# Odd mixer: level products on half the columns, retention's attention ahead of the states, value rows centred when turned

## The diff under test

1. Level products: for the levels 1 to 5, `u`, `dx` and `dxt` are formed only for the half of the columns that can change ("older" or "newer" half of each block of twice the level's size), 32 columns in place of 64. The additions on VectorE and the copies on ScalarE act on that half; GpSimd clears the stale half of `u` before each level.
2. Retention: `scores(0)` comes before the last level's products, `scores(2)` after them, `attend` after one more piece; its statistics and normalisation on VectorE come before the later state copies, its transposes before `from_state(3)`.
3. Value rows: `v` is turned by a matmul with a centring matrix (identity less 1/64 within a head) in place of a transpose, so that the recurrence's outputs have mean zero by head. The sum and the two subtractions on VectorE are gone; the squares are taken from PSUM, and the last steps are cut into halves.
4. Small things: low parts are formed in another order among VectorE's other steps; three small VectorE instructions move behind the first low parts; the up projections of rank 64 contract over 64 rows and the clearing of their tile is gone.

```diff
+    c["head_centre"] = (r == s) - (r // 64 == s // 64) / 64.0
...
+        halves = lambda t, lv: t.rearrange("p h (b q s) -> p h b q s", q=2, s=LEVELS[lv])
+        older, newer = (lambda t, lv: halves(t, lv)[:, :, :, 0, :]), (lambda t, lv: halves(t, lv)[:, :, :, 1, :])
+        packed = lambda b, lv: k.bank(b)[:, 0:HD * RC // 2].rearrange("p (h b s) -> p h b s", h=HD, s=LEVELS[lv])
...
 GpSimd
-            pool.memset(ups[:, :, :], 0.0).then_inc(s.zeroed, 1)
+            def clear(lv):
+                span = LEVELS[lv]
+                for a in range(TH):
+                    if lv > 1:
+                        pool.wait_ge(s.dxt_done, 2 * (lv - 2) + a + 1)
+                        stale = u[:, a, :, :].rearrange("p h (b q r s) -> p h b q r s", q=2, r=2, s=span // 2)[:, :, :, 1, 0, :]
+                    else:
+                        stale = newer(u[:, a, :, :], lv)
+                    pool.memset(stale, 0.0).then_inc(s.cleared, 1)
...
 TensorE
-                    each_unit(U[a], lambda h, c: off[rows[c], a, h, :], lambda h, c: xi[rows[c], a, h, :], s.u_done)
+                    each_unit(lambda h, c: packed(U[a], lv)[rows[c], h], lambda h, c: off[rows[c], a, h, :],
+                              lambda h, c: older(xi[rows[c], a, :, :], lv)[:, h], s.u_done)
...
-                    each_unit(DXT[a], lambda h, c: u[rows[c], a, h, :], lambda h, c: xt[rows[c], a, h, :], s.dxt_done)
+                    each_unit(lambda h, c: packed(DXT[a], lv)[rows[c], h], lambda h, c: u[rows[c], a, h, :],
+                              lambda h, c: newer(xt[rows[c], a, :, :], lv)[:, h], s.dxt_done)
...
-            turn(2, v, 0, s.turned)
+            turn_centred(2, v, 0, s.turned)
...
+                if lv == L - 1:
+                    scores(0)
                 level_x(lv)
...
+            scores(2)
...
+            pieces(1)
+            attend()
             pieces(32 - done[0])
-            scores(0)
...
-            scores(2)
...
-            attend()
+            turn_back(lambda a, i: xr[:, a, i, :], 0, s.o_turned)
             pe.wait_ge(s.state_ready, 3)
             from_state(3)
...
 ScalarE
-                    act.copy(u[:, a, :, :], units(k.bank(U[a]))).then_inc(s.u_kept, 1)
+                    act.wait_ge(s.cleared, 2 * (lv - 1) + a + 1)
+                    act.copy(older(u[:, a, :, :], lv), packed(U[a], lv)).then_inc(s.u_kept, 1)
...
-            act.activation(ysq_tile, yc, ACT.Square, scale=RC ** -0.5).then_inc(s.squared, 1)
+            act.wait_ge(s.z_done, 3)
+            for d in range(2):
+                act.activation(ysq[:, d, :, :], y2[:, d, :, :], ACT.Square, scale=RC ** -0.5).then_inc(s.squared, 1)
...
 VectorE
+            lo(2)
             mix(2, r, 0, 4, s.r_scaled, s.mixed)
-            lo(1)
...
-            lo(1)
             mix(3, v, 8, 4, s.v_scaled, s.mixed)
...
             dve.tensor_tensor(flat(bonus), k.bank(UP[4], 2), flat(v), ALU.mult).then_inc(s.bonus_kept, 1)
+            lo(1)
...
-            step(dve.tensor_reduce(sums[:, :, :], y2, AX.X, ALU.add))
-            for d in range(2):
-                ins = dve.scalar_tensor_tensor(out=by_head(yc)[:, d, :, :], in0=bc(sums[:, d, :], 2, RC), scalar=-1.0 / RC, in1=y2[:, d, :, :],
-                                               op0=ALU.mult, op1=ALU.add)
...
+            for a in range(TH):
+                dve.tensor_tensor(yc[:, a, :, :].rearrange("p (q d) t -> p d q t", d=2), y2[:, :, a * HP:(a + 1) * HP, :],
+                                  bc(rstd[:, :, a * HP:(a + 1) * HP], 3, RC), ALU.mult).then_inc(s.y_normal, 1)
+            for i in range(2):
+                y, at = k.h[:, 4 + 2 * i:6 + 2 * i, :], slice(2 * i, 2 * i + 2)
+                dve.wait_ge(s.y_turned, i + 1)
+                step(dve.tensor_tensor(y, tiles_of(5 + i), gate[:, at, :], ALU.mult))
+                step(dve.tensor_tensor(y, y, bonus[:, at, :], ALU.add))
```

More of the change, by code:

```diff
@@ L50 @@
 CONST_COLS = [
-    ("ident", P), ("ones", P), ("head_ones", P),
+    ("ident", P), ("ones", P), ("head_ones", P), ("head_centre", P),
     ("before", P), ("slots", CAP), ("earlier", E * E),
@@ L1068 @@
 ODD_SEMS = (
-    "ret_loaded", "ups_loaded", "rw_loaded", "zeroed", "low_scaled", "low_mixed", "low_ready", "up_done", "sig_kept", "a_kept", "root_kept", "g_kept", "k_scaled",
+    "ret_loaded", "ups_loaded", "rw_loaded", "cleared", "small_ready", "low_scaled", "low_mixed", "low_ready", "up_done", "sig_kept", "a_kept", "root_kept", "g_kept", "k_scaled",
     "r_scaled", "v_scaled", "mixed", "weighted_k", "squared_k", "key_log", "summed", "decay_exp", "bonus_ready", "bonus_kept",
@@ L1072 @@
     "dx_done", "dxt_done", "x_ready", "xt_ready", "decayed", "more_turned", "more_kept", "xa_done", "xa_kept", "d_done", "m_kept",
-    "q_done", "q_kept", "step_done", "state_ready", "y_done", "z_done", "centred", "squared", "var_ready", "var_log", "rooted", "y_normal",
+    "q_done", "q_kept", "step_done", "state_ready", "y_done", "z_done", "squared", "var_ready", "var_log", "rooted", "y_normal",
     "y_turned", "rq_kept", "rk_kept", "rv_kept", "rg_kept", "rot_done", "rot_read", "rotated", "scored", "p_ready", "o_done", "stats_ready",
@@ L1113, in odd_mixer @@
         stats, mean_var, ret_rstd = sb("stats", [P, TH, 4, 6]), sb("mean_var", [P, TH, 4, 2]), sb("ret_rstd", [P, TH, 4])
-        sums, rstd = sb("sums", [P, 2, HD]), sb("y_rstd", [P, 2 * HD])
+        rstd = sb("y_rstd", [P, 2, HD])
         by_token = lambda t, h: t.rearrange("p m t -> p (m t)").rearrange("p (a h d) -> p a h d", a=TH, h=h)
@@ L1118, in odd_mixer @@
         yc = by_token(k.h[:, 4:8, :], HD)
-        ysq_tile = by_token(sq_tile, HD)
+        ysq = sq_tile.rearrange("p m t -> p (m t)").rearrange("p (d g t) -> p d g t", d=2, t=RC)
         wc = lambda n: consts[:, RW_AT[n][0]:RW_AT[n][1]]
@@ L1125, in odd_mixer @@
         tiles = lambda n: out(n).rearrange("p (m t) -> p m t", t=T)
+        tiles_of = lambda b: k.bank(b).rearrange("p (m t) -> p m t", t=T)
         rows = [slice(0, RC), slice(RC, P)]
         units = lambda b, n=RC: b.rearrange("p (h t) -> p h t", t=n)
+        y2 = k.bank(2, 2).rearrange("p (d g t) -> p d g t", d=2, t=RC)
         UP = (4, 6, 4, 6, 4)
         U, DX, DXT, SIDE, INPUT, Y, QUERY = (4, 6), (4, 6), (5, 7), (5, 7), (4, 5, 6), 2, (4, 7)
+        halves = lambda t, lv: t.rearrange("p h (b q s) -> p h b q s", q=2, s=LEVELS[lv])
+        older, newer = (lambda t, lv: halves(t, lv)[:, :, :, 0, :]), (lambda t, lv: halves(t, lv)[:, :, :, 1, :])
+        packed = lambda b, lv: k.bank(b)[:, 0:HD * RC // 2].rearrange("p (h b s) -> p h b s", h=HD, s=LEVELS[lv])
         xa = lambda a, c, p, hd: aw[rows[c], a, hd * HP + p, 0, :]
@@ L1136, in _ @@
             sp.dma_start(ret_consts[:, :], g.ret_consts).then_inc(s.ret_loaded, 16)
-            sp.wait_ge(s.zeroed, 1)
             sp.dma_start(ups[0:64, 0, :], g.o_rw_w_up[0]).then_inc(s.ups_loaded, 16)
@@ L1145, in _ @@
         def _(pool):
-            pool.memset(ups[:, :, :], 0.0).then_inc(s.zeroed, 1)
+            def clear(lv):
[7 more added lines that the diff above has]
+                    pool.memset(stale, 0.0).then_inc(s.cleared, 1)
+            pool.wait_ge(s.up_done, 3)
+            clear(1)
             pool.wait_ge(s.rw_loaded, 16)
@@ L1153, in _ @@
                                        bc(bc(wc("levels")[:, lv * RC:(lv + 1) * RC], 1, HP), 1, 2), ALU.mult).then_inc(s.off_ready, 1)
+                if lv > 1:
+                    clear(lv)
         @block.tensor
@@ L1178, in extra @@
                 ins.then_inc(s.up_done, 1)
-            up = lambda i: lambda t: ups[:, i, t * P:(t + 1) * P]
+            up = lambda i, at=slice(0, P): lambda t: ups[at, i, t * P:(t + 1) * P]
             head = lambda t: k.c("head_ones")
@@ L1185, in turn, with turn_centred @@
                     ins = pe.transpose(k.bank(bank)[:, p * P:(p + 1) * P], src[:, p, a * P:(a + 1) * P], k.c("ident"))
+                ins.then_inc(sem, 1)
+            def turn_centred(bank, src, a, sem):
+                for p in range(HP):
+                    ins = pe.matmul(k.bank(bank)[:, p * P:(p + 1) * P], src[:, p, a * P:(a + 1) * P], k.c("head_centre"), start=True, stop=True)
                 ins.then_inc(sem, 1)
@@ L1197, in grams, with each_unit @@
                     ins.then_inc(s.gram_done, 1)
-            def each_unit(bank, lhsT, rhs, sem):
+            def each_unit(out, lhsT, rhs, sem):
                 for h in range(HD):
                     for c in range(2):
-                        ins = pe.matmul(k.bank(bank)[rows[c], h * RC:(h + 1) * RC], lhsT(h, c), rhs(h, c), start=True, stop=True)
+                        ins = pe.matmul(out(h, c), lhsT(h, c), rhs(h, c), start=True, stop=True)
                 ins.then_inc(sem, 1)
+            whole = lambda bank: lambda h, c: k.bank(bank)[rows[c], h * RC:(h + 1) * RC]
             def level_u(lv):
@@ L1216, in level_x @@
                     if lv < L - 1:
```

(110 more changed lines are left out.)

3 lines of the change are left out of this document (removed).

## The program it belongs to

```python
def odd_mixer(h, ...):
    p = h @ w_in                                   # 1024 x 3840
    r_q, r_k, r_v, r_g = split(p[..., :2048])      # retention: 4 heads of 128
    y_ret = head_layer_norm(retention(rotary(r_q), rotary(r_k), r_v)) * ret_norm_g * silu(r_g)
    p_rw = p_rw + (token_shift(p_rw) - p_rw) * mu  # RWKV-7: 8 heads of 64
    x_r, x_k, x_v, x_dl, x_al, x_gl = split(p_rw)
    decay = exp(-exp(-softplus(-(w0 + tanh(x_dl) @ w_up)) - 0.5))
    a = sigmoid(a0 + x_al @ a_up);  g_out = sigmoid(x_gl) @ g_up
    # recurrence, for each token:
    #   S = S (diag(w_t) - kk_t (kk_t * a_t)^T) + v_t k_t^T,   y_t = S r_t
    y_rw = head_layer_norm(y_rw) * ln_g + ln_b     # mean over the 64 entries of a head
    y_rw = (y_rw + bonus) * g_out
    return concatenate([y_ret, y_rw]) @ w_out
```

## Baseline

| what | before |
|---|---|
| median time | 1716.4 us |
| profiled execution | 1716.85 us, span 1715.1 us |
| PE busy | 1603.2 us (93%) |
| DVE busy | 1283.8 us (75%) |
| ACT busy | 1061.6 us (62%) |
| POOL busy | 25.8 us (2%) |
| mean granted clock | 0.97 |

### Its profile

How to read it: one execution, slowest core, us unless ns; L and a number is a source line. 1 busy time by engine, 2 the same in 40 slices (tenths; PEclk the granted TensorE clock), 3 DMA queues, 4 the chain that set the end, 5 groups by cost and what they waited for, 6 DMA issues and landing times.

```text
span 1715.1 us, 27952 instructions
## 1 busy us (share of the span) xinstructions
PE 1603.2 (93%) x10608; PEld 1405.0 (82%) x10608; DVE 1283.8 (75%) x1389; ACT 1061.6 (62%) x1217; POOL 25.8 (2%) x28
## 2 busy tenths in 40 slices
PE   5988799999689877899999999999999999999997
PEld 4868799999678776788888888888888888888886
DVE  5974554444676444699899899898898898898996
ACT  3634444444553212587778777777787777787785
POOL 0000000000001100000000000000000000000000
PEclk9999899999899997799999999999999999999999
DMA  6433345544431201999999999999999999999970
GB/s 206 143 132 113 120 175 197 186 167 164 161 128 51 100 2 59 393 394 382 321 376 371 323 374 375 323 370 368 333 371 347 347 378 339 355 372 344 356 277 26
DMA packets 193038, 442.41 MB, mean 258 GB/s; under 512 B 10416, under 2 KB 11840, under 8 KB 192960
## 3 DMA queue, kind: packets, MB, share of 16 engines
q1 hardware_dynamic: 192960, 441.33, 71.4%
HBM read 440.26 MB, written 1.05 MB: 257 GB/s over the span
## 4 chain that ended last, share of the span: by engine, by line
PE 59%; ACT 0%; DVE 0%; issue 0%; DVEq 0%
PE ps L1981 18%; PE ps L1983 18%; PE ps L1982 18%; PE ps L2131 2%; PE ps L2187 1%; PE ps L2212 1%; PE ps L1892 0%; PE ps L1876 0%; PE ps L1871 0%; PE ps L2140 0%; PE ps L2252 0%; PE ps L2197 0%; DVE res L2241 0%; DVE moe_rows_lo L1922 0%; DVEq L2268 0%
## 5 line engine op out<-in xcount | busy, mean ns | idle before, releaser
L1975 DVE TENSOR_TENSOR moe_w_lo<-ring_more,moe_w_hi 128x1024 fp32r<-128x1024 f32 x384 | 459.5, 1222 | 71.5 <-ACT moe_w_hi L1969 57.5
L1969 ACT CAST moe_w_hi<-ring_more 128x1024 fp32r<-128x1024 f32 x384 | 397.2, 1051 | 67.4 <-PE ps L1983 67.3
L1975 DVE TENSOR_TENSOR moe_w_lo<-ring,moe_w_hi 128x1024 fp32r<-128x1024 f32 x288 | 347.1, 1222 | 37.9 <-ACT moe_w_hi L1969 24.0
L1981 PE MATMUL ps<-moe_w_hi,moe_tok_hi 128*128 128x512 f32 x896 | 355.4, 397 | 0.8 <-ACT moe_tok_lo L2010 0.8
L1983 PE MATMUL ps<-moe_w_lo,moe_tok_hi 128*128 128x512 f32 x896 | 350.4, 391 | 0.0
L1982 PE MATMUL ps<-moe_w_hi,moe_tok_lo 128*128 128x512 f32 x896 | 349.7, 390 | 0.0
L1969 ACT CAST moe_w_hi<-ring 128x1024 fp32r<-128x1024 f32 x288 | 299.9, 1050 | 68.2 <-PE ps L1983 68.2
L1983 PEld LDWEIGHTS ps<-moe_w_lo,moe_tok_hi 128*128 128x128 f32 x896 | 168.7, 188 | 36.2
L1981 PEld LDWEIGHTS ps<-moe_w_hi,moe_tok_hi 128*128 128x128 f32 x896 | 168.9, 188 | 34.1 <-issue 0.9
L1982 PEld LDWEIGHTS ps<-moe_w_hi,moe_tok_lo 128*128 128x128 f32 x896 | 169.0, 189 | 33.6
L361 DVE TENSOR_TENSOR ffn_w_lo<-ring,ffn_w_hi 128x1024 fp32r<-128x1024 f32 x84 | 102.9, 1225 | 113.2 <-ACT ffn_w_hi L356 113.2
(11 more groups left out here) (410 smaller groups left out, 2508.8 us busy)
## 6 DMA issues: line engine op xcount, KB each, us to landing
ring_more<-in_o_moe_w_down_dram SPq DMA_DIRECT2D x80, 1024.0 KB, 5.1
ring<-in_o_moe_w_gate_dram SPq DMA_DIRECT2D x64, 1024.0 KB, 5.4
ring_more<-in_o_moe_w_up_dram SPq DMA_DIRECT2D x64, 1024.0 KB, 5.2
ring<-in_o_moe_w_up_dram SPq DMA_DIRECT2D x48, 1024.0 KB, 5.1
ring_more<-in_o_moe_w_gate_dram SPq DMA_DIRECT2D x48, 1024.0 KB, 5.5
ring<-in_o_moe_w_down_dram SPq DMA_DIRECT2D x32, 1024.0 KB, 5.0
ring<-in_e_w_in_dram SPq DMA_DIRECT2D x7, 2048.0 KB, 9.0
ring<-in_e_ffn_w_gate_dram SPq DMA_DIRECT2D x7, 2048.0 KB, 7.8
```

The source lines that it names most:

```text
L1969: act.copy(x.w_hi[:, j % X_SPLIT, :], expert_slot(k, j // 2)[:, j % 2 * PIECE:(j % 2 + 1) * PIECE]).then_inc(x.hi_ready, 1)
L1975: dve.tensor_tensor(x.w_lo[:, j % X_SPLIT, :], expert_slot(k, j // 2)[:, j % 2 * PIECE:(j % 2 + 1) * PIECE], x.w_hi[:, j % X_SPLIT, :].bit ...
L1981: pe.matmul(out, x_hi, hi, start=start, stop=False)
```

## Expected

TensorE was taken as busy in nearly every slice after the mixer, so the mixer's savings should reach the end: 7.5 + 3 + 3 + 0.5 + 1.5 = 15.5 us, from 1716.4 to 1701 us, range 1692 to 1709 us.

## On the chip

| | before | after |
|---|---|---|
| median time | 1716.22 us | 1684.99 us |
| profiled execution | 1716.85 us, span 1715.1 us | 1684.01 us, span 1682.2 us |
| PE busy | 1603.2 us | 1592.3 us |
| DVE busy | 1283.8 us | 1277.0 us |
| mean granted clock | 0.970 | 0.977 |

What follows compares the result with a forecast made beforehand.

Steps and rivals of the forecast that it cites:

- the levels' stretch: In the mixer's levels: 3 us saved on level products and 3 us on TensorE's waits for low parts.
- The term for the waits: TensorE's waits for low parts of weight pieces in the levels, 7.3 us seen: 3 us saved.
- The term for the clock: TensorE's clock falls less in the shorter idle time: 1.5 us saved.
- The term for the level products: Level products on half the columns, about 31 us: weight loading keeps most of the time, 3 us saved.
- The term for the tail: Last state product to last VectorE addition of the mixer: 17.3 us becomes 9 us, 1 us moved ahead, 7.5 us saved.
- The term for the mixer's start: At the start of the mixer: 0.5 us saved.
- The rival for a slower kernel: In the levels, GpSimd's clearing and short strided columns add 15 us, outweighing the tail: 1724 us; chance of slower 0.04.

## Afterwards

### Why the prediction was wrong

It forecast 1701 us, from five terms, with a range of 1692 to 1709 us; the kernel took 1684.99 us, against 1716.22 us. The direction was right, and so were the two stretches that it named, the levels and the tail behind the recurrence; the size was half of what came. The step that failed is the price of the levels' stretch: 3 us for TensorE's waits for low parts and 1.5 us for the clock, where the order of the low parts was worth 20.7 us by itself.

**The main cause is the order of the low parts.** VectorE forms the low parts of the weight pieces between its other steps, and TensorE runs the pieces in program order. The change lets VectorE form two low parts ahead of the mix of `r` in place of one behind it, and a third behind the bonus in place of ahead of the mix of `v`: one more in all before the levels. Before, VectorE entered the levels without any lead over TensorE: behind the last product of each level TensorE came to a piece whose low part VectorE formed only after that level's last addition, and waited 0.69 us for the addition and 1.22 us for the low part, 1.93 us in all, five times. The first of these, on VectorE and on TensorE of the kernel before:

```profile
543.04 0.69 DVE L1568 TENSOR_TENSOR o_xt<-o_xt,ps 128x512 f32<-128x512 f32 x1 [0.25 <-PE ps L1203]
543.65 2.35 DVE L361 TENSOR_TENSOR op_w_lo<-ring,op_w_hi 128x1024 fp32r<-128x1024 f32 x2
```

```profile
544.92 0.39 PE L400 MATMUL ps<-op_h_hi,op_w_hi 128*128 128x256 f32 x1 [1.93 <-DVE op_w_lo L361]
```

One piece more of lead takes all of that away. With the new order alone, and nothing else changed, the kernel took 1696.16 us in place of 1716.85 us, 20.7 us of the 31. With the order alone put back, the changed kernel took 1714.47 us in place of 1684.99 us, 29.5 us more.

**The term for the waits was mis-sized.** The prediction counted 3 us for waits for low parts, from one group of rows that showed 7.3 us in one stretch and one form of matmul. The waits view of the whole mixer held 17.8 us in eight waits, and 1.4 us was left. The group table splits a wait by the form of the matmul behind it and by the window. In the same window 3.9 us more stood beside the 128x512 form:

```profile
L400 PE MATMUL ps<-op_w_hi,op_h_hi 128*128 128x512 f32 x16 | 7.2, 448 | 3.9 <-DVE op_w_lo L361 3.9
```

Waits of 3.92 and 0.88 us lay ahead of the window, and the fifth of 1.93 us behind it. The prediction also took the waits as something that shrinks, by halved additions among others; the halved additions alone took 1.3 us off them and gave no time. A wait of this kind, caused by order and not by load (VectorE was busy for 25.3 of 45.7 us in the levels), goes altogether once the order is right.

**The term for the clock was mis-sized.** 1.5 us were counted for a clock that falls less in shorter idle time. What counted was the clock behind the short waits: with the low parts' order alone, the stretch from the scan to the first state copy went from a granted clock of 0.96 to 1.00, and TensorE's busy time for the same work from 137.91 to 131.28 us, 6.6 us. With the order put back in the changed kernel the clock was 0.90 and the busy time 12.8 us more. So a microsecond of wait removed here was worth 1.4 to 1.9 us of time (22.2 us for 15.6 us of idle time, 26.5 us for 13.7 us). The Trainium skill, in TensorE: Matmul & The Clock Gate, section Terms, counts the cost of a throttled time as that time multiplied by one less the clock's share, which is half of it here. By that rule, with 2 x (1 - 0.96) x 156.80 = 12.5 us at half clock before, the cost would be 6.3 us, an estimate; the trace agrees, with 6.6 us. For the order put back in the changed kernel the same working, less that of the changed kernel, gives 16.7 - 1.4 = 15.3 us, an estimate, against 12.8 us measured; in part of that time TensorE stood idle. In the output projection the shorter tail won no clock back: its 192 matmul instructions took 29.3 us at 0.86 before, 30.5 us at 0.82 after. The time at half clock there fell from 20.5 to 13.6 us, but what went was idle time.

```profile
652.30:681.60 29.30, 24.83 (x192) 24.66 (x192) 13.25 (x13) 10.26 (x12) 0.00 (x0) 0.86 0.09 26
```

```profile
619.80:650.30 30.50, 25.99 (x192) 25.82 (x192) 13.27 (x14) 10.26 (x12) 0.00 (x0) 0.82 0.09 25
```

**The term for the level products was wrong.** The prediction expected the loading of weights to keep most of their time, but not all of it, and gave 3 us to the halved columns. They gave next to nothing: 320 instructions of 64x64 took 10.9 us, and 320 of 64x32 took 10.9 us, 34 ns each; all three kinds took 30.3 us with all columns at full clock, and 30.1 us with half. With the products of all columns put back in the changed kernel it took 1685.85 us, ratio to the kernel before 0.9823 in place of 0.9821; with the half columns alone the kernel before became 0.9 us slower. VectorE's additions, 0.42 us in place of 0.69 us, saved nothing either once the waits were gone. The Trainium skill, in TensorE: Matmul & The Clock Gate, section LDWEIGHTS (loading the stationary operand), has the time of a weight load grow with the weights' columns; these are 64 in both kernels. The trace agrees: a load took 135 ns in the median in both kernels, and the 128-column loads of the weight pieces 192 ns or more in the mean. Whether the loads or a least time for each instruction holds the 34 ns no run here separates.

**The term for the tail was nearly right.** Forecast were 9 us from the last state product to the last VectorE addition of the mixer in place of 17.3 us, 1 us more ahead of it, and 7.5 us saved (17.3 - 9 - 1 is 7.3). The trace has 7.7 us and 1.1 us, so 8.5 us less. With the old tail put back the changed kernel took 1693.61 us, 8.6 us more. The term for the mixer's start, 0.5 us, was 1.8 us by the trace: the first of three small VectorE instructions, which the change moves behind the first low parts, took 1.36 us there, and 0.17 us at its new place.

**The rival for a slower kernel did not come.** GpSimd's clearing was to stand on the chain of each level, and the short strided columns to slow the level products by half. In the changed kernel TensorE was busy for all of the 38.08 us of the levels, the products took no longer, and GpSimd's busy time from the scan to the first state copy went from 14.04 to 17.12 us without effect.

Put together, measured kernels lead from one to the other: 1716.85 us before, 1696.16 us with the new order of the low parts (20.7 us less), 1693.61 us with everything but the tail (2.6 us less), 1684.99 us with the whole change (8.6 us less). The 2.6 us are the start, the up projections and the half columns together, and the start was not run alone; its 1.8 us are read from the trace (the first wait, 6.2 us before and 4.4 us after). The parts do not simply add, though. Taken out of the changed kernel, the order of the low parts cost 29.5 us: 26.5 us in the stretch from the scan to the first state copy, where it had given 22.2 us, as the clock fell further (0.90 against 0.96), and the rest outside it, where no cause is shown. And the tail by itself gave 3.3 us in the median, with an interval that includes no gain at all (ratio 0.9963 to 1.0006): its runs took either about 1708 us or about 1719 us, and why stays open.

### What to carry to other kernels

Sum the waits of the bottleneck engine for one releaser over the whole stage, in the waits view, before pricing a change; a group of rows by form or window shows only a part of them. When an engine in order waits for a helper that is idle part of the time, look at how far ahead the helper stands when a loop begins: one more item of lead, at a place where it has time, took the wait out of every turn here. Fewer columns in a matmul pay only while time goes with columns, so compare the time of one at two widths in the trace before counting on it.

### What the runs showed of the hardware

- 64-row matmul instructions, two row groups side by side, took 34 ns each with 32 moving columns and with 64 (10.9 us for 320 in both), but 58 ns with 128 columns (3.7 us for 64).
- A weight load of 64 columns took 135 ns in the median, with 32 moving columns behind it as with 64.
- Around waits of 1.66 us in an otherwise full stretch the granted clock fell to half, and stayed there for several microseconds. In the kernel before it fell behind three of the five waits of 1.93 us, each time about 1.5 us after TensorE had started again; the other two had no fall. How often it fell differed from kernel to kernel with nearly the same waits: 0.96 in the stretch with 17.8 us of waits for low parts, 0.90 with 16.0 us.
- The tail alone took either about 1708 us or about 1719 us, five times each, on the same chip.
